# A second softplus buffer in stick-breaking attention, made from one of ten gathered-row slots

### What does this kernel compute?

```python
# mixer B: 8 heads x 64, in blocks of 128 queries over the causal key prefix
z = einsum('bhqd,bhkd->bhqk', q_block, k[:kend]) * scale
log_1m_beta = where(mask, log_sigmoid(-z), 0.0)              # -softplus(z)
after = cumsum(log_1m_beta, axis=3, reverse=True) - log_1m_beta
a = where(mask, exp(log_sigmoid(z) + after), 0.0)
out = einsum('bhqk,bhkd->bhqd', a, v[:kend])
...
# channel mixer (PEER): 8 heads x 16 picks = 128 experts for each token
hid = einsum('td,thkd->thk', x, u_table[idx])
act = gelu(hid) * gate
out = einsum('thk,thkd->td', act, v_table[idx])
```

### What was edited?

From block 2 on, pairs use two softplus buffers in turn. The second lies in what was the tenth slot of the row ring, which then has nine. ScalarE, ahead of Abs, waits for the running sum of two pairs ago in place of the last pair's. Blocks 0 and 1 keep one buffer and the old wait.

```diff
-GATHER_RING = 10
+GATHER_RING = 9
...
-        sp = region(140, HEADS * P).rearrange("p (h q) -> p h q", h=HEADS)
+        sp_ring = [region(kib, HEADS * P).rearrange("p (h q) -> p h q", h=HEADS) for kib in (140, 100)]
...
+        def sp_of(b, i):
+
+            return sp_ring[(pairs_before(b) + i) % 2 if b >= 2 else 0]
...
-                dve.scalar_tensor_tensor(sp[:, hs], zc, 0.0, sp[:, hs], ALU.max, ALU.add).then_inc(sp_ready, 1)
+                dve.scalar_tensor_tensor(sp_of(b, i)[:, hs], zc, 0.0, sp_of(b, i)[:, hs], ALU.max, ALU.add).then_inc(sp_ready, 1)
...
                     act.wait_ge(z_done, 2 * n + c + 1)
-                    act.wait_ge(sum_ready, sums_before(b) + 2 * (i - 1) + c + 1)
-                steps.link(act.activation(sp[:, hs], z[:, c, :].rearrange("p (h q) -> p h q", q=P), ACT.Abs))
-                steps.link(act.activation(sp[:, hs], sp[:, hs], ACT.Exp, scale=-1.0))
-                act.activation(sp[:, hs], sp[:, hs], ACT.Ln, bias=one_col[:]).then_inc(ln_ready, 1)
+                    if b < 2:
+                        act.wait_ge(sum_ready, sums_before(b) + 2 * (i - 1) + c + 1)
+                    elif i >= 2:
+                        act.wait_ge(sum_ready, sums_before(b) + 2 * (i - 2) + c + 1)
+                steps.link(act.activation(sp_of(b, i)[:, hs], z[:, c, :].rearrange("p (h q) -> p h q", q=P), ACT.Abs))
+                steps.link(act.activation(sp_of(b, i)[:, hs], sp_of(b, i)[:, hs], ACT.Exp, scale=-1.0))
+                act.activation(sp_of(b, i)[:, hs], sp_of(b, i)[:, hs], ACT.Ln, bias=one_col[:]).then_inc(ln_ready, 1)
```

More of the change, by code:

```diff
@@ L489, in add_sum @@
                 if i == 0:
-                    dve.tensor_copy(sp_sum[:, hs], sp[:, hs]).then_inc(sum_ready, 1)
+                    dve.tensor_copy(sp_sum[:, hs], sp_of(b, i)[:, hs]).then_inc(sum_ready, 1)
                 else:
                     dve.wait_ge(sum_ready, sums_before(b) + 2 * (i - 1) + c + 1)
-                    dve.tensor_tensor(sp_sum[:, hs], sp_sum[:, hs], sp[:, hs], ALU.add).then_inc(sum_ready, 1)
+                    dve.tensor_tensor(sp_sum[:, hs], sp_sum[:, hs], sp_of(b, i)[:, hs], ALU.add).then_inc(sum_ready, 1)
             def norm_1(b):
@@ L1234, in sums @@
                 pe.wait_ge(sp_ready, 2 * n + c + 1)
-                mm = pe.matmul(z[:, c, :], neg_tri[:], sp[:, hs].rearrange("p h q -> p (h q)"), start=False, stop=True, skip_group_check=True)
+                mm = pe.matmul(z[:, c, :], neg_tri[:], sp_of(b, i)[:, hs].rearrange("p h q -> p (h q)"), start=False, stop=True, skip_group_check=True)
                 if i > 0:
```

### What does the profiler show before the change?

The page is one execution under the profiler, slowest core; times in us unless marked ns, Lnnn a source line. Parts: engine busy times, 40 slices in busy tenths (PEclk is TensorE's granted clock), DMA queues, the critical chain, the costliest instruction groups (busy, mean ns, idle before and its releaser), DMA issues.

```text
span 2965.0 us, 25958 instructions
## 1 busy us (share of the span) xinstructions
PE 2549.9 (86%) x8445; PEld 1310.9 (44%) x8445; DVE 2151.8 (73%) x4681; ACT 481.4 (16%) x951; POOL 1570.0 (53%) x1320
## 2 busy tenths in 40 slices
PE   6999976779687978788899999977889898989896
PEld 3445633336332345444555455433445444444443
DVE  6034787797788667778689898867778787787733
ACT  1021133331222311444200000000010000000000
POOL 0000244377173756676577676766757566666610
PEclk9999988889898989899999999998989999999998
DMA  6124667699596999899999999999999999999961
GB/s 225 57 92 149 207 193 256 213 327 385 198 353 233 364 347 404 327 394 384 366 401 402 402 401 398 401 400 396 400 371 389 405 401 405 401 402 402 398 236 60
DMA packets 306679, 959.52 MB, mean 324 GB/s; under 512 B 28657, under 2 KB 83697, under 8 KB 305009
## 3 DMA queue, kind: packets, MB, share of 16 engines
q0 software_dynamic: 185472, 675.37, 59.5%
q1 hardware_dynamic: 114912, 246.44, 22.8%
q10 hardware_dynamic: 6160, 36.05, 3.0%
HBM read 920.00 MB, written 37.75 MB: 323 GB/s over the span
## 4 chain that ended last, share of the span: by engine, by line
DMA 27%; PE 24%; POOL 20%; DVE 18%; issue 8%; ACT 3%; SPq 0%; DVEq 0%; ACTq 0%
POOL arena L894 20%; DMA arena<-in_peer_v,arena 13%; DMA arena<-in_peer_u,arena 11%; PE bank L1308 8%; PE bank L1179 5%; DVE arena L593 5%; DMA arena<-in_w_out 2%; PE bank L1410 2%; PE bank L1261 2%; PE bank L1331 2%; DVE arena L677 2%; PE bank L1402 1%; DVE arena L534 1%; PE bank L1315 1%; PE bank L1192 1%
## 5 line engine op out<-in xcount | busy, mean ns | idle before, releaser
L894 POOL DMA_INDIRECT arena<-in_peer_u,arena x640 | 815.8, 1275 | 734.6 <-DVE arena L593 338.4
L894 POOL DMA_INDIRECT arena<-in_peer_v,arena x640 | 740.0, 1156 | 395.4 <-issue 159.4
L593 DVE SCALAR_TENSOR_TENSOR arena<-arena 128x1024 f32<-128x1024 f32 x640 | 767.7, 1222 | 177.1 <-DMA arena<-in_peer_u,arena 171.8
L1410 PE MATMUL bank<-arena 128*128 128x512 f32 x1536 | 711.1, 614 | 110.8 <-DVE arena L752 110.2
L1402 PE MATMUL bank<-arena 128*128 128x384 f32 x2048 | 688.5, 490 | 17.5 <-ACT arena L1129 16.3
L677 DVE SCALAR_TENSOR_TENSOR arena<-arena 128x1024 f32<-128x1024 f32 x384 | 492.9, 1284 | 142.0 <-DMA arena<-in_peer_v,arena 118.2
L1402 PEld LDWEIGHTS bank<-arena 128*128 128x128 f32 x2048 | 392.2, 192 | 320.0 <-issue 83.6
L1410 PEld LDWEIGHTS bank<-arena 128*128 128x128 f32 x1536 | 299.2, 197 | 481.1 <-issue 457.7
L1129 ACT ACTIVATE arena<-bank 128x384 f32<-128x384 f32 x128 | 62.5, 491 | 1260.4 <-PE bank L1402 884.1
L1331 PE MATMUL bank<-arena 128*32 128x512 f32 x1024 | 195.2, 638 | 61.0 <-DMA arena<-in_peer_v,arena 60.7
L1308 PE MATMUL bank<-arena 128*128 128x384 f32 (+1 forms) x768 | 229.5, 453 | 2.5 <-issue 2.4
(11 more groups left out here) (142 smaller groups left out, 1880.6 us busy)
## 6 DMA issues: line engine op xcount, KB each, us to landing
arena<-in_u_tiles SPq DMA_DIRECT2D x128, 512.0 KB, 22.4
arena<-in_peer_v SPq DMA_DIRECT2D x128, 512.0 KB, 19.8
arena<-in_w_out SPq DMA_DIRECT2D x64, 512.0 KB, 4.7
arena<-in_wq_chunks SPq DMA_DIRECT2D x48, 512.0 KB, 6.8
gates_scratch<-arena ACTq DMA_DIRECT2D x12, 2048.0 KB, 10.6
arena<-gates_scratch SPq DMA_DIRECT2D x32, 768.0 KB, 20.9
arena<-in_w_in_chunks SPq DMA_DIRECT2D x24, 512.0 KB, 3.3
arena<-in_peer_u,arena POOLq DMA_INDIRECT x640, 12.3
```

The lines of the kernel that those rows point to most:

```text
L593: dve.scalar_tensor_tensor(row, row, 1.0, x1_row(b), ALU.mult, ALU.mult, accum_out=into).then_inc(u_free, 1)
L894: pool.indirect_dma_start(g_rows[:, slot, :], None, table, bass.IndirectOffsetOnAxis(ap=indices, axis=0)).then_inc(g_loaded[slot], 16)
L1410: mm = pe.matmul(bank[:, 2 + o, :], act_ring[:, j % ACT_RING, cols(o // 2)], vt_ring[:, j % VT_RING, cols(o % 2, HALF)], start=(j == 0), s ...
```

### How fast was the old version?

| | before |
|---|---|
| median of three runs | 2968.91 us (2965.72 to 2976.55) |
| the profiled execution | 2966.78 us, span 2965.0 us |
| mean granted TensorE clock | 0.943 |
| PE / DVE / ACT / POOL busy | 2549.9 / 2151.8 / 481.4 / 1570.0 us |
| DMA | 959.52 MB, mean 324 GB/s |
| DVE waits for u rows and v rows, 1400 to 2800 us | 117.9 and 106.6 us |
| last Ln of attention begins at | 1036.1 us |
| indirect gather (128 rows of 4 KB) | x1280, median 12.3 us from issue to landing |

### Faster or slower?

Run time stayed within half a per cent, up by 0.26%.

| | before | after |
|---|---|---|
| median of 20 runs | 2968.85 us (2960.03 to 2979.7) | 2977.48 us (2968.2 to 2984.8) |
| ratio to before | | 1.0026, 95% interval 1.0014 to 1.0037 |
| the profiled execution | 2966.78 us | 2976.66 us |

The account below looks back on a forecast made before the run. The prediction took attention of blocks 2 to 7 to be set by a loop through three engines with VectorE nearly always busy, and the dense stage by full DMA engines. Sum: 2969 - 32 + 5 = 2942 us, range 2912 to 2982 us.

Parts of the forecast that it names:

- The wait for the running sum is mostly not on the path: Attention, blocks 2 to 7: ScalarE's 58.2 and 80.1 us waits are mostly its own idle time; VectorE's logarithm wait is 64.4 us.
- Half of 64.4 us of VectorE's waits: Attention, blocks 2 to 7: the second buffer removes half of VectorE's waits for the logarithm, a gain of 32 us.
- the first pair of a block: Attention: VectorE's single 11.9 us wait is a block's opening chain of scores, cap and logarithm, which stays whatever the buffers.
- 5 us for the slot: Row ring: one slot less costs an estimated 5 us in bursts and stages with DMA not full; dense stage keeps its length.
- The strongest way to the other side: Row gathers: nine slots alone set the rate, 1.75 us becomes 1.95 us over some 500 rows, 100 us, about 3040 us.
- The front's gain moves everything behind it: Dense stage: its bytes don't change, so the attention gain of 32 us moves the whole stage forward.

### Why was the prediction wrong?

The kernel took 2977.48 us where 2942 us were predicted (range 2912 to 2982 us), with the chance on faster at 0.58: it moved the other way, 8.6 us slower than 2968.85 us. That the time lies inside the range is no merit of the sum, whose gain was too large and whose cost too small. **The main cause is the slot taken from the row ring, in the two stretches where TensorE multiplies with gathered v rows four at a time** (the lane products, line 1331 before and 1338 after; one stretch lies beside attention of blocks 6 and 7, the other beside the gate stage, between attention and the dense stage). With nine slots and nothing else changed the kernel took 2990.66 us, beside 2968.02 us for the kernel before; with nine slots for those v rows alone it took 2985.89 us. The second buffer's gain is real but smaller than that cost: in blocks 2 to 5 alone, with ten slots kept, the kernel took 2955.15 us.

Point by point:

- **The wait for the running sum is mostly not on the path, and what reaches VectorE is its wait for the logarithm: held for blocks 2 to 5.** ScalarE waited 58.2 us there for the sum, and the change moved the end of block 5 by 13.5 us. VectorE's wait for the logarithm fell from 21.5 to 9.9 us. "Half of it" was right in this stretch. Part of the 13.5 us is chance: in four traces with one buffer block 5 ended at 659.3 to 664.7 us, in four with two buffers at 649.6 to 653.2 us, on average 10.6 us apart.
- **Half of 64.4 us of VectorE's waits, 32 us, as the gain: the second failing step, a term too large.** 42.9 us of the 64.4 us lie in blocks 6 and 7, and there VectorE's wait did not fall (46.2 us). Its longest piece, 11.9 us, was taken for the first pair of a block; it is a second pair, and it stands behind TensorE's lane products. The scores that ScalarE needs come behind them in TensorE's order, so a second softplus buffer can't help. In the kernel before, TensorE waits 16 us for the first v row and starts its lane products at 808.38 us. It works through them until 820.9 us, with short waits for rows between, and only then makes the scores. GpSimd could gather that first row no earlier: it had waited 59 us for VectorE's copy of the picks' indices (line 632). The timeline (start us, us, instruction, idle before it):

```profile
803.32 0.37 POOL L910 COPY arena<-arena 128x32 f32<-128x32 f32 x1 [58.98 <-DVE arena L632]
...
808.38 5.40 PE L1331 MATMUL bank<-arena 128*32 128x512 f32 x6 [15.96 <-DMA arena<-in_peer_v,arena]
...
821.47 1.13 PE L1227 MATMUL bank<-arena 128*128 128x256 f32 x4
...
824.68 0.69 DVE L476 SCALAR_TENSOR_TENSOR arena<-bank,arena 128x512 f32<-128x512 f32 x1 [11.89 <-ACT arena L996]
```

  The kernel after has the same in block 7 (L1234 are the scores, L1001 and L1003 ScalarE's Abs and Ln, L480 VectorE's softplus). TensorE goes through lane products from 1004.93 us on, waiting for rows several times; the scores (L1234) come at 1015.74 us, ScalarE had been idle for 11.09 us and VectorE for 12.30 us:

```profile
1007.43 2.38 PE L1338 MATMUL bank<-arena 128*32 128x512 f32 x12 [1.22 <-DMA arena<-in_peer_v,arena]
...
1015.74 1.13 PE L1234 MATMUL bank<-arena 128*128 128x256 f32 x4
...
1016.91 0.60 ACT L1001 ACTIVATE arena<-bank 128x512 f32<-128x512 f32 x1 [11.09 <-PE bank L1234]
...
1018.95 0.69 DVE L480 SCALAR_TENSOR_TENSOR arena<-bank,arena 128x512 f32<-128x512 f32 x1 [12.30 <-ACT arena L1003]
```

  The gain of the buffer came to about 13 us in all, by two pairs: 2990.66 to 2977.48 us with nine slots (both blocks 2 to 5 and 6 to 7), 2968.02 to 2955.15 us with ten (2 to 5 only). Each of these differences has an interval of 5 to 9 us to either side, so they don't settle what blocks 6 and 7 gave. From the first to the last softplus of these blocks the traces with nine slots took 273.9 and 271.4 us with one buffer, and 270.3, 267.9 and 270.7 us with two: some 3 us less, and two traces with ten slots and one buffer (264.0 and 268.5 us) lie further apart than that. So they gave a few us at most, where the sum had half of 42.9 us.
- **5 us for the slot: the first failing step, a term too small, and the one that turned the sign.** It measured 20 to 23 us with nine slots alone (ratio 1.0068 of 2968 us, and the difference of the medians, 22.6 us). The step took the dense stage as the place where the ring matters, and there it was right: from the first hidden tile to the last output tile it takes 1491.5 us with ten slots and 1491.2 us with nine, at 403 GB/s and a DMA share of 1.03. It did not ask about the stages between. Beside the gate stage TensorE takes four v rows to a step, and a slot comes free only after the step. There the DMA share is 0.98 with ten slots and not 1.03, GpSimd waits 34.6 us for TensorE to free slots, and TensorE's matmuls wait 36.1 us for rows, all of it in the trace of the kernel before. In the changed kernel these become 52.1 us and 45.1 us, the same matmuls take 5.3 us more of busy time, and the lane products' stretch grows from 232.5 to 246.6 us. Blocks 6 and 7, with the same kind of row, take 271.4 and 273.9 us with one softplus buffer and nine slots, for 264.0 and 268.5 us with ten. With the tenth slot given back after attention, from the gate stage on, the changed kernel took 2961.63 us, and that stretch 229.2 us.
- **The strongest way to the other side named the wrong stage.** It had nine slots setting the rate over 500 rows of the dense stage, for about 100 us. The mechanism, a rate set by the number of slots, was the one that decided, with 256 other rows. With eight slots for these rows it took 267.5 us for the stretch beside the gate stage and 3010.95 us in all, with one softplus buffer.
- **The front's gain moves everything behind it: held by the times, not seen in a trace.** With the second buffer in blocks 2 to 5 and ten slots kept, the median was 12.9 us lower. The one trace of that kernel is of its longest run (2966.15 us) and has the dense stage starting only 0.6 us earlier than before.

The change by stages, from the traces before and after: -13.5 us to the end of block 5, +6.3 us in blocks 6 and 7, +13.5 us from there to the first hidden tile (14.1 us of it in the lane products of block 1, less small shifts), +3.6 us in the dense stage, together +9.9 us; the two profiled executions differ by 9.9 us. The +3.6 us of the dense stage is no effect of the ring, as that stage took 1491.2 us with nine slots in one trace and 1495.1 us in another.

The Trainium skill, in "Perfetto Trace Analysis", section "Optimization Strategy", reads the same gap coming back through a stretch as a possible sign of too few buffers. The traces agree for the gate stage: the matmuls' waits for v rows are 22 pieces there before the change, and they grew with each slot taken (36.1 us with ten slots, 45.1 to 47.1 us with nine, 58.5 us with eight).

What stays open: how much a second buffer is worth in blocks 6 and 7 with ten slots wasn't tried. Nor is the run with rows taken and freed one by one (nine slots, two buffers, 2963.92 us) split into its freeing and its order of matmuls, and whether TensorE's clock fell in the gate stage because of the waits (0.91 before, 0.88 after) is not shown.

### What carries over to other kernels?

Before a slot is taken from a shared ring, go through every stage that uses the ring and read in each who waits for slots and who waits for rows. Where both stand in the same stretch (here GpSimd 34.6 us for slots and TensorE's matmuls 36.1 us for rows) the ring may set the pace there, even at a DMA share of 0.98. It is a sign and no proof, as the dense stage has both waits as well and didn't feel the slot. From 1400 to 2800 us of the kernel before, VectorE waited 117.9 and 106.6 us for rows, and GpSimd waited for VectorE to free slots as follows:

```profile
POOL arena L894 <- DVE arena L593: 145.9, 87, 19.7
POOL arena L894 <- DVE arena L677: 137.9, 85, 10.2
```

What differed is the DMA share, 1.03 for 0.98, and who waits: in the dense stage it is VectorE with its row products, in the gate stage TensorE, which has that stage's other matmuls behind them. Which of the two decides isn't shown. What settles it is a run with the slot taken and nothing else changed.

A buffer that is needed for one stage only can be given back after it: two softplus buffers with the tenth slot back after attention took 2961.63 us, and two buffers for blocks 2 to 5 in memory that was idle then took 2955.15 us.

When several instructions free slots together, taking and freeing them one at a time can be worth as much as a slot: nine slots done that way, with the matmuls in another order, took 2963.92 us instead of 2977.48 us.

### What did the runs show that was not expected?

- A DMA share near 1 isn't the same as being bound by it. At 0.98 (377 GB/s, 1197 to 1431 us) the kernel before lost 14 us there with one slot less (0.95, 359 GB/s in the same window of the kernel after), while the dense stage at 1.03 lost nothing.
- A row's time in its slot adapts only in part to the number of slots. If all slots are in use throughout, an estimate from the stretches for 128 rows is: 232.5 / 128 x 10 = 18.2 us of slot time to a row with ten slots, 249.1 / 128 x 9 = 17.5 us with nine, 267.5 / 128 x 8 = 16.7 us with eight. Were the DMA engines the only bound, the stretch would have stayed at 232.5 us and the slot time fallen to 14.5 us at eight.
- A gather's own time is about half of that, and with eight slots it is clearly shorter: its median in that stage was 9.1, 7.8 and 9.2 us in three traces with ten slots, 8.2, 8.7 and 8.5 us in three with nine, and 6.8 us with eight. In the kernel after the v rows land as follows, in us from issue:

```profile
DMA to landing us min/median/max: 4.2/8.2/12.2
```

  The Trainium skill, in "DMA: Bandwidth & Descriptors", section "Anatomy of one DMA — SWDGE (gpsimd) path", gives about 2.0 us and the bytes at 436 GB/s for one transfer; for the 512 KiB of a row an estimate by it is 3.2 us. The fastest here took 4.2 us, longer than that, and the median 8.2 us.
